# Scores of two heads at a time on the two row halves, parts split out of PSUM

## The chip, the cores and the metric

The kernel runs on one core of a Trainium2 chip. The metric is the device time of one execution in microseconds (us). TensorE is called PE in the profile, its weight loads PEld, VectorE DVE, ScalarE ACT, GpSimd POOL, and the queue of SyncE that issues most transfers SP.

## What is computed

One layer of a streaming encoder, for 1024 prompt rows and 64 sample rows (with a cache of 512 earlier rows). Cut to the part that matters:

```python
h = rmsnorm(x) * (1 + scale) + shift
p = split(h @ w_in)                       # a_q, a_k, a_v, a_z, indexer, b_q, b_k, b_v, b_z, gates
q, k = rmsnorm per head (64 wide), 8 query heads on 2 key heads, for branches A and B
# branch A: each query attends over its top-k keys (picked by an indexer), chunk causal
# branch B: sliding window of its own chunk of 64 and two before, with sinks
logits = q @ k.T / 8 + bias[rel]          # the unpicked ones at -1e30
out = softmax(logits) @ v
y = x + gate * ((sigmoid(g_a) * (out_a * silu(z_a) @ w_oa) + sigmoid(g_b) * (...)) @ w_out)
```

The tolerance asks for products of nearly fp32 quality: an operand is written as a high part of type fp32r and a low part (the rest), and products of the parts are summed.

## The kernel before

The kernel goes through an indexer, whose selection of keys keeps DVE busy until 527 us, beside it the input projection in pieces of 24 matmuls on PE (until 556.6 us), **the attention stage (556.6 to about 805 us)**, and the output projections.

The attention stage runs over 136 units `UNITS` (line 429). A unit is one head of one tile of 128 query rows in one branch: tiles 0 to 7 with 8 heads in branch A (128·(tile+1) keys) and 8 in branch B (256 keys, 128 in tile 0), then the sample tile with 4 and 4 units of 576 and 192 keys, each unit holding two heads of 64 rows. Heads are taken as 0, 4, 1, 5, ... (`HEADS`, line 427), so that two successive units read the two key heads. All engines run the same loop over steps `s` from -23 to 144, each with its own part, in program order:

- PE (lines 1891 to 1947): the products of unit `s` (line 1919; the mask of branch A is added by a matmul with a bf16 identity, line 1923), then the transposes of step `s` (`TP`, lines 472 to 488, issued at lines 1855, 1864, 1878), then, at odd `s`, the products with the values of units `s-5` and `s-4` (line 1945). Before the products of unit `u` it waits for `min_done >= u-1`: unit `u-2`, whose banks are written again, has been read. Unit `u` has banks `2(u%2)` and `2(u%2)+1`.
- DVE (1546 to 1628): FIN (the last product of a group of heads with z, 1577), then the reduction of unit `s` (1594: adds the bias, takes the minimum, writes PB; `min_done`), then its share of the step's evacuations from PSUM (`t_evac`, 542 to 596), reciprocals.
- ACT: its share of the evacuations, then the exponential of unit `s` (1299).
- POOL: NORM_AT (995 to 1010) multiplies q and k by the norm weights and scales, SPLIT_AT (1011 to 1032) makes high and low parts `QS` and `KS`, and ZR_AT multiplies by 1/denominator.

P transposes of unit `u` come at step `u+3` (units of over 256 keys, one group of up to four 128x128 transposes per 512 keys) or for two units together at an even step. `EV` (513 to 520) says who evacuates: for units of over 512 keys ACT the first half and DVE the second.

Before the change a head's q is one stack of 128 rows, high part on 64 rows and low part on the other 64, and the keys are two arrays whose rows hold the high part twice and the low part twice. A unit needs two fp32r matmuls of full height per 512 keys. The stacks come out of the transposes of `QS` and `KS`: per tile four groups Q and two groups K, each of four fp32r transposes; per block of the cache one more group of four (C), from `KSC`. Those of tile `tt` stand at steps 16(tt-1)+9 to +14.

Of the kernel before, what the change touches and what calls it, by code (L numbers as in the profile page):

```python
# [61 lines left out]
def build_program(nc, t):  # L62

    ctx = ExitStack()
    with ctx:
# [101 lines left out]
        KTA = at("KTA", [128, 2, 2, SEQ], F32R, 40960)  # L167
        KTAS = at("KTAS", [128, 2, 2, PAST + DEC], F32R, 57344)
        QKV = at("QKV", [128, 2, NAT_W], F32, WB)
        QS = at("QS", [128, 16, 2, HD], F32R, WB + 12288)  # L170
        KS = at("KS", [128, 4, 4, HD], F32R, WB + 20480)
        QT = [at("QT0", [128, 16, 128], F32R, WB + 24576), at("QT1", [128, 16, 128], F32R, WB + 65536)]
        QTP = at("QTP", [128, 16, DEC], F32R, WB + 24576)
        BTAP = at("BTAP", [128, 4, PAST + DEC], F32, 23552)
        BTBP = at("BTBP", [128, 4, WIN + DEC], F32, 121856)
        IDP = at("IDP", [DEC, 2, DEC], BF16, 66560)
        SINKP = at("SINKP", [128, 4], F32, 66816)
        NSINKP = at("NSINKP", [128, 4], F32, 66848)
        BT0 = at("BT0", [128, 8, 128], F32, WB + 65536)
        VA0 = at("VA0", [128, 128], F32, SCB + 18432)  # L180
        KTB = at("KTB", [128, 2, 2, SEQ], F32R, 102400)
        KTBS = at("KTBS", [128, 2, 2, WIN + DEC], F32R, 118784)
# [4 lines left out]
        XNB = at("XNB", [128, 20, HD], F32, XB + 8192)  # L187
        XG = at("XG", [128, 20, HD], F32, XB + 13312)
# [8 lines left out]
        KSC = at("KSC", [128, 2, 4, HD], F32R, SCB + 16384)  # L197
# [7 lines left out]
        ZST = [at(f"ZST{g}", [128, KD, GROUPS[g][1]], F32, (WB, WB + 12288, 98304)[g]) for g in range(3)]  # L205
# [99 lines left out]
        qkv_in = [sem(f"qkv_in{i}") for i in range(2)]  # L305
# [3 lines left out]
        qs_hi = sem("qs_hi")  # L309
        qs_lo = sem("qs_lo")  # L310
        k_out = sem("k_out")
        copy_out = sem("copy_out")
        cache_hi = sem("cache_hi")
        cache_lo = sem("cache_lo")
# [139 lines left out]

        def p_col(u, b):

            return 128 * (b + (u % 2) * ((unit_keys(u) + 127) // 128) * paired(u))
# [21 lines left out]
        for tt in range(NT):  # L479
            base = 16 * (tt - 1)  # L480
# [10 lines left out]
        EARLY_T = 4  # L491
        assert all(TQ[n][1] == ("Q", 0, n) for n in range(EARLY_T))
        PREP0 = {16 * (tt - 1): tt for tt in range(NT)}
        CACHE_STEP = {16 * (2 + i): i for i in range(5)}
        LOAD_AT, NORM_AT, SPLIT_AT = -7, -5, 2
# [16 lines left out]

        EV = []
        for q, (_, x) in enumerate(TQ):
            if x[0] == "P" and unit_keys(x[1]) > 512:
# [6 lines left out]
        def evacs(q):  # L522

            return EV[:q + 1].count("V"), EV[:q + 1].count("S")
# [9 lines left out]
        def wait_evac(eng, q):  # L534

            eng.wait_ge(tev_dve if EV[q] == "V" else tev_act, evacs(q)[EV[q] == "S"])
# [5 lines left out]
        def t_evac(eng, copy, x, done):  # L542
# [23 lines left out]
            elif x[0] == "Q":  # L566
                if x[1] == 1:
                    eng.wait_ge(min_done, 8)
                if x[1] >= 2:
                    eng.wait_ge(qk_pe, 16 * (x[1] - 1))  # L570
                r = rows_of(x[1])
                last = copy(QTP[:, 4 * x[2]:4 * x[2] + 4, :] if x[1] == SAMPLE else QT[x[1] % 2][:, 4 * x[2]:4 * x[2] + 4, :], src[:, :, 0:r])
# [9 lines left out]
            elif x[0] == "R":  # L582
# [4 lines left out]
            else:  # L587
                if x[0] == "C":
                    dst = KTAS[:, :, :, 128 * x[1]:128 * (x[1] + 1)] if x[1] < 4 else KTBS[:, :, :, 0:WIN]
                elif x[1] == SAMPLE:  # L590
                    dst = KTBS[:, :, :, WIN:WIN + DEC] if x[2] else KTAS[:, :, :, PAST:PAST + DEC]
                else:
                    dst = (KTB if x[2] else KTA)[:, :, :, tcols(x[1])]
# [482 lines left out]
        def _(act):  # L1076
# [183 lines left out]
            for s in range(S0, S1):  # L1260
# [25 lines left out]
                if s == 32:  # L1286
                    act.wait_ge(rest_in, 96)
# [757 lines left out]
```

## Time and profile before

| what | us |
|---|---|
| three runs | 996.74, 999.85, 999.96 (median 999.85) |
| the profiled execution | 1004.23 |
| its span in the trace | 1002.4 |
| PE busy | 949.6 (95%) |
| PE weight loads busy | 850.8 (85%) |
| DVE, ACT, POOL busy | 660.6, 398.4, 377.9 |

The page of the profile gives a busy share of each engine and, in forty slices, the clock that PE was granted. PE's clock has two levels, 1.2 and 2.4 GHz; the rows show them as 0.50 and 1.00. A busy PE is not yet a PE at its best, since matmuls overlap: below, the time from the start of one group to the start of the next is read rather than the duration. 82% of the chain that ended last is PE.

### The profile page before, as it was taken

How to read it: one execution, taken by the hardware profiler on the slowest of the kernel's cores; microseconds unless marked ns; L12 is line 12 of the kernel's file. 1: busy time of each engine (PE TensorE's matmuls, PEld its weight loads, DVE VectorE, ACT ScalarE, POOL GpSimd, SP SyncE). 2: the span in 40 equal slices, each digit the busy share in tenths (PEclk: the TensorE clock that was granted, in tenths of full speed). 3: DMA queues.
4: the chain of work that ended last, by engine and by line, in shares of the span. 5: the costliest groups of instructions: out<-in, count | busy, mean ns of one | idle time of the engine just before them, and what ended most of it. 6: DMA issues, size and time to landing. Idle time of an engine off the chain costs nothing.

```text
span 1002.4 us, 17554 instructions
## 1 busy us (share of the span) xinstructions
PE 949.6 (95%) x6431; PEld 850.8 (85%) x6431; DVE 660.6 (66%) x1378; ACT 398.4 (40%) x1178; POOL 377.9 (38%) x424
## 2 busy tenths in 40 slices
PE   4859999999999999999999898999999899999998
PEld 2558887888889999999999776788778599999998
DVE  6563366999999999999990476766665763331121
ACT  5664566454322322121211465666665622212100
POOL 0262124222243533121234376766630135536332
PEclk9989999999999999999999699999999899999999
DMA  9820013753461323232141834443325655524342
GB/s 323 310 76 22 25 39 111 218 170 106 146 203 65 112 81 109 76 115 70 62 145 52 258 107 129 119 120 109 106 62 143 198 160 178 154 77 152 109 132 74
DMA packets 110906, 125.85 MB, mean 126 GB/s; under 512 B 10969, under 2 KB 88153, under 8 KB 110698
## 3 DMA queue, kind: packets, MB, share of 16 engines
q1 hardware_dynamic: 100418, 113.77, 36.5%
q10 hardware_dynamic: 10408, 11.01, 3.6%
q8 instruction: 51, 0.84, 0.4%
q14 instruction: 29, 0.24, 0.1%
HBM read 94.96 MB, written 35.75 MB: 130 GB/s over the span
## 4 chain that ended last, share of the span: by engine, by line
PE 82%; issue 4%; POOL 4%; DMA 3%; DVE 3%; ACT 3%; SPq 1%; POOLq 0%; DVEq 0%; ACTq 0%
PE PS L1667 19%; PE PS L1669 19%; PE PS L1668 19%; PE PS L1945 6%; PE PS L1919 6%; PE PS L1855 4%; PE PS L1764 2%; PE PS L1878 2%; PE PS L1923 1%; POOL YO L1072 1%; PE PS L1728 1%; DMA XN<-in_x_prompt 1%; PE PS L1676 1%; DMA VB<-snat 1%; DMA URAW<-in_w_out 1%
## 5 line engine op out<-in xcount | busy, mean ns | idle before, releaser
L1667 PE MATMUL PS<-HH,WH 128*128 128x384 f32 (+1 forms) x576 | 188.8, 328 | 0.0
L1669 PE MATMUL PS<-HH,WL 128*128 128x384 f32 (+1 forms) x576 | 187.9, 326 | 0.0
L1668 PE MATMUL PS<-HL,WH 128*128 128x384 f32 (+1 forms) x576 | 187.7, 326 | 0.0
L1493 DVE MAX8 M<-SC 128x8 f32<-128x384 f32 (+3 forms) x210 | 174.8, 870 | 11.6 <-DVE SC L1498 11.0
L1498 DVE MATCH_REPLACE8 SC<-M,SC 128x384 f32<-128x384 f32 (+3 forms) x210 | 179.9, 864 | 0.0
L923 POOL TENSOR_TENSOR WL<-RAW,WH 128x512 fp32r<-128x512 f32 x72 | 93.9, 1309 | 159.2 <-ACT WH L1091 159.2
L1667 PEld LDWEIGHTS PS<-HH,WH 128*128 128x128 f32 x576 | 108.1, 188 | 3.7 <-issue 3.7
L1667 PE MATMUL PS<-WH,HH 128*128 128x512 f32 (+2 forms) x264 | 100.4, 380 | 8.7 <-DVE HL L1437 8.7
L1668 PEld LDWEIGHTS PS<-HL,WH 128*128 128x128 f32 x576 | 108.1, 188 | 0.0
L1669 PEld LDWEIGHTS PS<-HH,WL 128*128 128x128 f32 x576 | 108.1, 188 | 0.0
L1668 PE MATMUL PS<-WL,HH 128*128 128x512 f32 (+2 forms) x264 | 98.8, 374 | 0.0
L1669 PE MATMUL PS<-WH,HL 128*128 128x512 f32 (+2 forms) x264 | 98.7, 374 | 0.0
L1299 ACT ACTIVATE PB<-PB,NM 128x256 f32<-128x256 f32 (+9 forms) x136 | 86.2, 634 | 23.7 <-DVE NM L1594 22.6
L1225 ACT ACTIVATE STG<-PS 128x384 f32<-128x384 f32 (+1 forms) x48 | 22.7, 474 | 155.1 <-PE PS L1669 155.1
L1667 PE MATMUL PS<-UH,MH 128*128 128x256 f32 x256 | 72.6, 283 | 0.0
L1668 PE MATMUL PS<-UL,MH 128*128 128x256 f32 x256 | 72.5, 283 | 0.0
L1669 PE MATMUL PS<-UH,ML 128*128 128x256 f32 x256 | 72.3, 282 | 0.0
L1594 DVE CUSTOM_DVE_ANT_0 PB<-PS,BTA 128x256 f32<-128x256 f32 (+6 forms) x56 | 46.1, 823 | 34.0 <-PE PS L1923 23.9
L1855 PE MATMUL PS<-IDF,PB 128*128 128x128 f32 (+1 forms) x436 | 66.1, 281 | 0.6 <-ACT PT L563 0.6
L1667 PEld LDWEIGHTS PS<-WH,HH 128*128 128x128 f32 (+1 forms) x264 | 50.7, 192 | 17.6 <-POOL WL L923 8.5
L1667 PE MATMUL PS<-ZH,WOH 128*128 128x384 f32 (+1 forms) x192 | 63.2, 329 | 1.9 <-POOL WOL L1058 1.9
L1669 PE MATMUL PS<-ZH,WOL 128*128 128x384 f32 (+1 forms) x192 | 63.0, 328 | 0.0
(232 smaller groups left out, 1974.7 us busy)
## 6 DMA issues: line engine op xcount, KB each, us to landing
RAW<-in_w_all SPq DMA_DIRECT2D x72, 256.0 KB, 2.7
gz<-STG SPq DMA_DIRECT2D x48, 192.0 KB, 1.9
WADA<-in_w_ada SPq DMA_DIRECT2D x16, 512.0 KB, 12.0
snat<-STG SPq DMA_DIRECT2D x24, 256.0 KB, 2.0
QKV<-snat SPq DMA_DIRECT2D x8, 768.0 KB, 5.3
GT<-gz SPq DMA_DIRECT2D x32, 192.0 KB, 2.5
XN<-in_x_prompt SPq DMA_DIRECT2D x8, 512.0 KB, 6.1
btad<-bvd ACTq DMA_DIRECT2D x4, 1024.0 KB
```

Source lines behind the costliest of these rows:

```text
L923: nc.gpsimd.tensor_tensor(WL[c % 2][:, k, 0:cw], raw, WH[c % 2][:, k, 0:cw].bitcast(F32), ALU.subtract).then_inc(lo_done, 1)
L1225: nc.scalar.activation(STG[:, q % 3, 0:gn], bank(pbank(p))[:, 0:gn], ACT.Sigmoid).then_inc(piece_ev, 1)
L1299: nc.scalar.activation(PB[u % NPB][0:r, 0:nk], PB[u % NPB][0:r, 0:nk], ACT.Exp, scale=-1.0, bias=NM[0:r, br, h:h + 1], accum_out=DEN[0:r, ...
L1493: V.max(M8[0:r, a, :], w).then_inc(sel_step, 1)
L1498: V.match_replace(w, M8[0:r, a, :], w, TAKEN).then_inc(sel_step, 1)
L1594: V.tensor_tensor_reduce(out=PB[u % NPB][0:r, 0:nk], in0=v, in1=bias, scale=1.0, scalar=init, op0=ALU.add, op1=ALU.min, accum_out=NM[0:r, ...
L1667: T.matmul(out, wh, mh, start=first, stop=False)
L1668: T.matmul(out, wh, ml, start=False, stop=False)
L1669: return T.matmul(out, wl, mh, start=False, stop=last)
L1855: last = T.transpose(out[0:m, c:c + r], PB[v % NPB][0:r, 128 * b:128 * b + m], IDF[0:r, 0:r])
L1919: last = T.matmul(out, q, keys[:, kv, part, k0 + b:k0 + b + m], start=(part == 0), stop=(part == 1 and br == 1))
L1945: last = T.matmul(PS[half, 7, 128 * h:128 * h + r], v, PT[PSLOT[u + kv] % 3][0:m, p_col(u + kv, b):p_col(u + kv, b) + r], start=(b == 0), ...
```

## The change

1. Products. Two successive units, on key heads 0 and 1, are taken together. The transposed q of the even unit lies on rows 0 to 63 and that of the odd unit on rows 64 to 127, and so do the keys. Each unit has three matmuls of 64 rows per 512 keys (high·high, low·high, high·low), and the two units take turns; the masks follow for both. The pair `(s+1, s+2)` is issued at odd `s`, ahead of that step's transposes.
2. Banks. A unit of at most 512 keys has one bank, one of two that alternate. A unit of more has both, as before. `scores_free` gives what PE waits for before a pair.
3. Parts. q and k are transposed as they are, in fp32 (per tile two groups Q of four and one group K of two; one transpose per cache block). ACT copies PSUM into the high part (`split_high`), DVE subtracts it from PSUM into the low part (`split_low`). `QS`, `KS`, `KSC`, `XNB` and SPLIT_AT go away; POOL keeps NORM_AT, writing to two buffers `XX`.
4. Places. Transposes of tiles 0 and 1 move into the projection's last pieces (`EARLY_AT`); those of later tiles stand at steps 16(tt-1)+9, +11, +13. Buffers move; the loads of BT0 and QKV are arranged anew; the sample's mask and identity are padded with zeros to 128 rows.

```diff
+        def scores_of(u):
+
+            b = 2 * (u % 2)
+            if unit_keys(u) > 512:
+                return PS[:, b:b + 2, :].rearrange("p b n -> p (b n)")
+            return bank(b + u // 2 % 2)
+
+        def scores_free(u):
+
+            return u if max(unit_keys(u), unit_keys(u - 2) if u >= 2 else 0) > 512 else u - 2
...
-            for j in range(4):
-                TP[base + 9 + j].append(("Q", tt, j))
-            for j in range(2):
-                TP[base + 13 + j].append(("K", tt, j))
+            for n, x in enumerate((("K", tt, 0), ("Q", tt, 0), ("Q", tt, 1))):
+                TP[16 * (tt - 1) + 9 + 2 * n if tt >= 2 else 3 * tt + n - 14].append(x)
...
+        EARLY_AT = {NP - 6: (0, 1), NP - 5: (2,), NP - 2: (3, 4), NP - 1: (5,)}
...
+        def split_high(act, x):
+
+            act.wait_ge(tr_pe, TIDX[x] + 1)
...
+            for high, _, src in split_parts(x):
+                last = nc.scalar.copy(high, src)
+            last.then_inc(split_hi, 1)
+
+        def split_low(dve, x):
+
+            dve.wait_ge(split_hi, EV[:TIDX[x] + 1].count("L"))
+            for high, low, src in split_parts(x):
+                last = nc.vector.tensor_tensor(low, src, high.bitcast(F32), ALU.subtract)
+            last.then_inc(tev_dve, 1)
...
-                if 0 <= s < NU:
-                    u = s
+                if 0 <= s + 1 < NU and s % 2:
+                    first = s + 1
+                    tt, br, h = UNITS[first]
+                    nk = unit_keys(first)
...
-                    if u >= 2:
-                        pe.wait_ge(min_done, u - 1)
+                    if scores_free(first) > 0:
+                        pe.wait_ge(min_done, scores_free(first))
...
+                        for n, (pq, pk) in enumerate(((0, 0), (1, 0), (0, 1))):
+                            for u in (first, first + 1):
+                                half = slice(HD * (u % 2), HD * (u % 2) + HD)
...
+                                last[u] = T.matmul(scores_of(u)[:, b:b + m], q, keys[half, pk, k0 + b:k0 + b + m],
+                                                   start=(n == 0), stop=(n == 2 and br == 1))
+                    for u in (first, first + 1):
+                        if br == 0:
+                            ident = IDP[:].rearrange("p a n -> p (a n)") if tt == SAMPLE else IDB[:]
+                            for b in range(0, nk, 512):
+                                m = min(512, nk - b)
+                                last[u] = T.matmul(scores_of(u)[:, b:b + m], ident, MASK[:, MOFF[tt] + b:MOFF[tt] + b + m], start=False, stop=True)
+                        last[u].then_inc(qk_pe, 1)
```

## Rows read from the trace of the kernel before

**Rows 1.** Busy time by stretch: PE, PEld, DVE, ACT, POOL, then PE's clock, DMA.
```profile
560.50:581.00 20.50, 18.21 (x98) 14.89 (x97) 11.82 (x48) 9.49 (x38) 11.22 (x15) 0.50 0.88 269
...
611.20:615.10 3.90, 1.41 (x17) 1.20 (x18) 1.28 (x5) 1.11 (x5) 2.34 (x5) 1.00 0.33 74
615.10:618.60 3.50, 3.50 (x24) 3.20 (x26) 1.86 (x6) 1.86 (x5) 1.50 (x2) 0.51 0.58 217
618.60:785.80 167.20, 164.46 (x1510) 129.09 (x1507) 110.26 (x280) 105.88 (x262) 83.84 (x104) 1.00 0.40 114
785.80:789.20 3.40, 1.90 (x14) 1.30 (x13) 3.40 (x9) 2.39 (x8) 0.00 (x0) 1.00 1.14 317
789.20:792.60 3.40, 3.40 (x26) 2.36 (x24) 2.54 (x5) 2.14 (x6) 0.64 (x1) 0.51 0.79 205
```

**Rows 2.** Waits of PE, 556 to 805 us: total us, times, longest.
```profile
PE PS L1945 <- DVE PT L558: 2.6, 9, 0.4
PE PS L1878 <- POOL KS L1030: 2.5, 1, 2.5
...
PE PS L1945 <- ACT PT L558: 1.9, 6, 0.8
```

**Rows 3.** Instructions of line 1878, the transposes of Q and K parts.
```profile
L1878 PE MATMUL PS<-IDR,QS x144: 222/249/455, 543.1 to 772.2; 128*128 128x128 f32 x128, 64*128 64x64 f32 x16
...
L1878 PE MATMUL PS<-IDR,KS x72: 223/250/455, 557.1 to 774.9; 128*128 128x128 f32 x64, 64*128 64x64 f32 x8
```

**Rows 4.** Timeline of PE, tile 3 in branch B: start, us, line, operation.
```profile
620.05 0.47 PE L1919 MATMUL PS<-KTB,QT 128*128 128x256 f32 x2
620.36 0.46 PE L1878 MATMUL PS<-IDR,KS 128*128 128x128 f32 x4
620.75 0.66 PE L1945 MATMUL PS<-PT,VB 128*64 128x128 f32 x8
621.34 0.50 PE L1919 MATMUL PS<-KTB,QT 128*128 128x256 f32 x2
621.68 0.60 PE L1855 MATMUL PS<-IDF,PB 128*128 128x128 f32 x4
```

**Rows 5.** Timeline of PE, tile 7 in branch A.
```profile
753.05 1.97 PE L1945 MATMUL PS<-PT,VA 128*64 128x128 f32 x32
754.95 0.73 PE L1919 MATMUL PS<-KTA,QT 128*128 128x512 f32 x2
755.52 0.39 PE L1923 MATMUL PS<-MASK,IDB 128*128 128x512 bf16 x1
...
756.44 1.04 PE L1855 MATMUL PS<-IDF,PB 128*128 128x128 f32 x8
757.24 0.71 PE L1919 MATMUL PS<-KTA,QT 128*128 128x512 f32 x2
```

**Rows 6.** Timeline of PE, matmuls on column groups of 32 (line 1676).
```profile
44.82 1.07 PE L1676 MATMUL PS<-WADA,CSIL 128*32 128x256 f32 x16
45.82 0.42 PE L1667 MATMUL PS<-WH,HH 128*128 128x324 f32 x1
46.08 0.31 PE L1668 MATMUL PS<-WL,HH 128*128 128x324 f32 x1
```

**Rows 7.** Timeline of PE, a mask on 64 rows in the sample tile.
```profile
780.65 0.39 PE L1923 MATMUL PS<-MASK,IDP 64*128 64x512 bf16 x1
780.97 0.41 PE L1919 MATMUL PS<-KTAS,QTP 128*128 128x64 f32 x2
```

**Rows 8.** Reductions by keys (lines: busy us, mean ns), then a copy from DVE's timeline.
```profile
L1594 DVE CUSTOM_DVE_ANT_0 PB<-PS,BTA 128x1024 f32<-128x1024 f32 x8 | 9.8, 1224 | 7.4 <-PE PS L1923 5.4 <-issue 2.0
...
L1594 DVE CUSTOM_DVE_ANT_0 PB<-PS,BTA 128x640 f32<-128x640 f32 x8 | 6.6, 823 | 4.3 <-PE PS L1923 3.0 <-issue 1.3
...
748.01 0.69 DVE L563 COPY PT<-PS 128x512 f32<-128x512 f32 x1
```

**Rows 9.** PE's timeline where it waited for a reduction.
```profile
567.58 0.66 PE L1919 MATMUL PS<-KTB,QT 128*128 128x128 f32 x2 [2.04 <-DVE NM L1594]
```

More of the change, by code:

```diff
@@ L304, in build_program @@
         zt_in = [sem(f"zt_in{i}") for i in range(2)]
-        qkv_in = [sem(f"qkv_in{i}") for i in range(2)]
+        qkv_in = sem("qkv_in")
         rms_ready = sem("rms_ready")
@@ L490, in build_program @@
         TIDX = {x: q for q, (_, x) in enumerate(TQ)}
-        EARLY_T = 4
-        assert all(TQ[n][1] == ("Q", 0, n) for n in range(EARLY_T))
+        EARLY_T = 6
+        EARLY_AT = {NP - 6: (0, 1), NP - 5: (2,), NP - 2: (3, 4), NP - 1: (5,)}
+        assert all(TQ[n][1][0] in "KQ" and TQ[n][1][1] == n // 3 for n in range(EARLY_T))
         PREP0 = {16 * (tt - 1): tt for tt in range(NT)}
-        CACHE_STEP = {16 * (2 + i): i for i in range(5)}
-        LOAD_AT, NORM_AT, SPLIT_AT = -7, -5, 2
+        LOAD_AT, NORM_AT, STORE_AT = -7, -5, 2
         RD_AT, FIN_AT = ({GEND[g] + d: g for g in range(2 * NT)} for d in (1, 4))
@@ L1238, in _ @@
                     bias_table(j)
-                if c == NCH - 1 and j == 9:
-                    t_evac(act, nc.scalar.copy, TQ[1][1], tev_act)
+                for n in EARLY_AT.get(p, ()):
+                    split_high(act, TQ[n][1])
             def attention_high(q):
@@ L1291, in _ @@
                 for x in TP[s]:
-                    if EV[TIDX[x]] == "S" and TIDX[x] != 1:
+                    if split(x) and TIDX[x] >= EARLY_T:
+                        split_high(act, x)
+                    elif EV[TIDX[x]] == "S":
                         t_evac(act, nc.scalar.copy, x, tev_act)
@@ L1316, in _ @@
                     attention_high(2)
-                if s in CACHE_STEP:
-                    i = CACHE_STEP[s]
-                    if i >= 1:
-                        act.wait_ge(tr_pe, TIDX[("C", i - 1, 0)] + 1)
-                    for d in range(2):
-                        last = nc.scalar.activation(KSC[:, :, d, :], CK[:, i, :].rearrange("p (h d) -> p h d", h=2), ACT.Copy)
-                    last.then_inc(cache_hi, 1)
             act.wait_ge(pv_pe, NU // 2)
@@ L1885, in _ @@
                     ada_gate(GATE_AT[p])
-                for n in {NP - 4: (0, 1), NP - 2: (2, 3)}.get(p, ()):
+                for n in EARLY_AT.get(p, ()):
                     transposes(TQ[n][1])
@@ L1914, in _ @@
-                    kv = h // 2 if tt == SAMPLE else h // 4
+                        keys, k0 = (KTBS, 0) if tt == SAMPLE else (KT[:, 1], 128 * max(tt - 1, 0))
+                    last = {}
                     for b in range(0, nk, 512):
                         m = min(512, nk - b)
-                        out = PS[:, 2 * (u % 2) + b // 512, 0:m]
-                        for part in range(2):
-                            last = T.matmul(out, q, keys[:, kv, part, k0 + b:k0 + b + m],
-                                            start=(part == 0), stop=(part == 1 and br == 1))
-                        if br == 0:
-                            r = rows_of(tt)
-                            last = T.matmul(out, ident, MASK[0:r, MOFF[tt] + b:MOFF[tt] + b + m], start=False, stop=True)
```

217 lines of the change are left out of this document (92 added, 125 removed).

## The prediction

> **What bounds the kernel now.** I read the page first (PE is busy throughout, and most of the chain that ended last), then the busy time by stretch, PE's list of waits, and PE's and DVE's timelines. In the attention stage PE is the engine that counts: from 618.6 to 785.8 us it is busy 164.46 of 167.20 us at full clock, while DVE has 110.26 [rows 1]. What PE does there is the time; what DVE, ACT and POOL do is free as long as PE never waits. PE waits little: 2.5 us once for POOL's low parts of K, 2.6 and 1.9 us in fifteen waits for the copies ahead of the value products [rows 2]. Two things are to be kept in mind. After a stretch with 1.41 us of work in 3.90, the clock was 0.51 for the next 3.5 us, and after one with 1.90 us of work in 3.40 again; the start of the stage ran 20.50 us at 0.50 [rows 1].
>
> **Transposes: 12 us off PE, and 2 more by their place.** Before there are 144 and 72 of them [rows 3] and 20 for the cache, in groups of four. A group of four fp32r ones takes 620.75 - 620.36 = 0.39 us [rows 4]. After, a tile has ten in fp32. Of these the P transposes give the price: eight last 1.04 us and four 0.60, so one more costs 0.11 [rows 4, 5]. A tile goes from 6 x 0.39 = 2.3 to 10 x 0.11 = 1.1 us: 1.2 us x 9 tiles = 10.8, and the five cache groups from 0.39 to about 0.15: 1.2. Together 12.0; bounds 9 and 15. Tile 1's groups leave the stretch at half clock, where they cost double: another 2.3.
>
> **POOL, early start, copies: 8 us.** SPLIT_AT goes away, and the q and k of a tile are ready some ten steps before they are transposed. The 2.5 us wait goes, and with it the 3.5 us at half clock behind it, worth 1.7 [rows 1, 2]: 4.2. The value products now have a whole pair of products between the P transposes and themselves instead of one unit, which covers the 4.5 us of small waits; I take 3.5. The stage's first products start up to 2 us earlier, but DVE still waits for the same transfers there: 0.5. ACT's copies and DVE's subtractions replace as many casts of the same size, off the path: 0. Sum 8.2; bounds 5 and 10.
>
> **Products: 7 us, if the two halves overlap.** Nothing before runs on two row halves; the nearest rows are the column groups. Sixteen fp32 matmuls of 256 columns on groups of 32 take 45.82 - 44.82 = 1.00 us, 0.06 each, and 32 of 128 columns on two column halves 754.95 - 753.05 = 1.90, again 0.06 each, while a full-width fp32 transpose of 128 columns takes 0.11 [rows 5, 6]. Different groups of columns do run at the same time; I take the same for rows. But a change of shape has a price: the product after the column groups needs 0.26 us to the next, which itself needs about 0.15, and a 512-column mask on 64 rows is followed after 0.32 us where a full one takes about 0.23 [rows 6, 7]. I take 0.1 us for going in, 0.1 for going out and 0.1 for a weight load that cannot be hidden: 0.3 a pair. In tile 7 a unit takes 756.44 - 754.95 = 1.49 us [rows 5], a pair 2.98, with eight streams of products and four of masks. After: six of products, four of masks, ten of 0.235, plus 0.3: 2.65. Gain 0.33. In branch B a pair costs 0.34 + 0.31 = 0.65 [rows 4], after it 3 x 0.12 + 0.3 = 0.66: nothing. Over the four pairs of tiles 2 to 7 in A (gains 0.07, 0.11, 0.2, 0.24, 0.3, 0.33) that is 5 us, and 1.9 for the sample, whose masks no longer change the shape. Bounds: if the change of shape is free, 0.2 x 68 = 14 more, 21 us; if the halves do not overlap, three more streams per pair, some 27600 columns x 3 at 0.42 ns, a loss of 35 - 7 = 28 us.
>
> The Trainium skill, "TensorEngine Tiling (Array Packing)", section Tiling Modes, says that changing the tiling mode drains the engine, which speaks against this change and agrees with the 0.1 us of rows 6 and 7; by its Key Properties alone, that tiles load and multiply in parallel, without the drain, the sum would be the 21 us.
>
> **The new wait: 38 us lost, most of it in tiles 4 to 7.** Units of over 512 keys fill both banks, and a pair fills all four. So `scores_free` makes PE wait for the reduction of both units of the pair before. Queued behind the wait on PE are the new pair, the step's transposes and the value products. DVE does the second unit's reduction only after its copy of the step before, and that copy waits for transposes which PE issues right ahead of the wait. So at each such wait PE stands for: the tail of the last transpose and hand-overs, 0.37 us (0.27 for a matmul's duration less its 0.11, and the rest between engines); a copy, 0.69 at full size [rows 8] and smaller where the second half of the keys is; and a reduction, 0.82 (640 keys) to 1.22 us (1024) [rows 8]. Such a wait for DVE is in the trace once, 2.04 us [rows 9], for another reason. Per tile there are five: the first behind branch B's copy and short reduction, about 1.5; the second, with no copy between but two reductions in a row against 1.3 us of PE's work, 0.6 in tile 4 to 1.3 in tile 7; the third 0.37 + 0.69 + reduction, 1.9 to 2.3; the fourth with FIN's 0.69 us in front as well, 2.3 to 3.2; the fifth 2.1 (with a cache block's split behind the copy) to 2.3. Tile 4: 8.4, tile 5: 9.2, tile 6: 9.9, tile 7: 10.6, the sample tile, where DVE is late anyway, 2: together 40. As PE and DVE will slip against each other a little in DVE's favour, I take 38; bounds 25 and 45. Units of at most 512 keys wait two units back and lose nothing.
>
> The same page of the skill, section Restrictions and Gotchas, warns that row tiling increases PSUM pressure and that different row tiles need different banks; this is the pressure that takes the second set of banks away here, and by it too the wait would stand.
>
> **The clock: 14 us.** Sixteen of these waits are of 1.5 us or more, in stretches of 5 to 9 us. Idle time of 1.5 us in 3.4 was followed by 3.4 us at half clock twice [rows 1]. Such a stretch costs up to 1.7 us. I take half of the sixteen: 8 x 1.7 = 14; bounds 0 and 27 (every wait), and more if the clock stays low as it did at the start.
>
> **The sum** against the profiled execution's 1004.2 us (span 1002.4): -12.0 - 2.3 - 8.2 - 6.9 + 38 + 14 = +22.6. The median of the runs is 999.85, 4.4 below the profiled one; I put the difference on the median: 1022.
>
> **Rivals.**
> (a) *The wait, but no loss of clock.* For it: 5 to 6 us of dense work lie between the waits in tiles 6 and 7. Against it: rows 1. 999.85 + 8.6 = 1008.
> (b) *The row halves do not overlap* (the change then doesn't do what it says). For it: no row shows two row halves; against it, the column groups of rows 5 and 6. PE has 35 us more: 1057.
> (c) *Faster.* DVE works ahead: the reductions and copies slip into PE's own transposes and value products, and the drain costs nothing. The place is the five waits per tile; it decides from a loss of under 29 us with the clock kept (my gains of 29.4), or of under 43 with products 14 us cheaper. With waits of 1 us each, 22 us, and free changes of shape: 999.85 - 43 + 22 = 979; with one of the two, about 993. Against it: DVE's order, in which the copy stands ahead of the reduction, is fixed by the program.
> (d) *The clock stays low* through tiles 4 to 7, as in 560.5 to 581: some 60 us of work there double in part, 1060 to 1075.
>
> **Chances.** Forecast (waits and part of the clock, 1012 to 1040) 0.50; (a) 0.15; (b) 0.08; (c) 0.17; (d) 0.10. The range 998 to 1052 leaves out most of (c), half of (b) and (d). A measurement of this kernel can tell about 0.3% from no change, 3 us. Faster by more 0.17, within it 0.05, slower by more 0.78.
>
> **What would show it.** In the trace after: the two units' matmuls start nearly together and a tile 7 pair takes about 2.65 us from its first product to the next transposes (4 if the halves do not overlap); the list of waits has PE's products waiting for DVE's reduction (L1594's successor) for some 35 to 40 us in about 22 waits of 0.6 to 3 us; line 1878's successor has 95 matmuls; no wait for POOL; the busy time by stretch shows PE at some 75% in tiles 4 to 7 with dips of the clock right behind waits. I am wrong if the waits sum to under 25 us, if the clock never dips between 640 and 790 us, or if pairs in branch B get cheaper by over 0.1 us.

## The result

The changed kernel takes 1042.41 us in the median of four runs (1038.16 to 1047.35), against 999.85 before: 1.0435 times as long, 95% interval 1.0385 to 1.0486. The prediction was 1022 with a range of 998 to 1052, and slower at 0.78. The profiled execution took 1041.89 us, with a span of 1040.1; before it was 1004.23 and 1002.4.

TensorE's line of the page, first part (busy us, share of the span, instructions):

```profile
PE 947.2 (91%) x6451; PEld 833.0 (80%) x6462; DVE 655.6 (63%) x1384; ACT 394.7 (38%) x1171; POOL 306.0 (29%) x306
```

TensorE's busy time is 2.4 us less than before (949.6), the time in which it does nothing went from 1002.4 - 949.6 = 52.8 to 1040.1 - 947.2 = 92.9 us. So the 37.7 us of span are 40.1 us of standing still less 2.4 of work, and the 2.4 are themselves a difference between work saved and a lower clock, as shown below.

Waits of PE in the kernel after, 540 to 850 us (us in total, times, longest), which answer to [rows 2]:

```profile
PE PS L1913 <- DVE NM L1588: 46.1, 25, 6.2
...
PE PS L1942 <- DVE ATS L1571: 1.6, 1, 1.6
PE PS L1942 <- DVE PT L598: 1.4, 3, 0.7
```

Line 1913 is the pair's products, NM is what VectorE's reduction (line 1588) writes. The wait for GpSimd of [rows 2] is gone, and waits for the reductions have come in its place: 46.1 us in 25 waits, where before there were 2.3 us in two.

Busy time by stretch in the kernel after (columns as in [rows 1]: PE, PEld, DVE, ACT, POOL, PE's clock, DMA):

```profile
640.00:642.30 2.30, 1.14 (x12) 1.10 (x12) 1.01 (x5) 1.20 (x4) 2.22 (x3) 1.00 0.46 116
642.30:645.70 3.40, 3.06 (x17) 1.83 (x16) 0.91 (x3) 0.00 (x0) 0.86 (x2) 0.50 0.22 77
694.90:696.90 2.00, 1.13 (x12) 0.98 (x12) 0.81 (x2) 0.67 (x2) 0.00 (x0) 1.00 0.75 175
696.90:700.30 3.40, 3.40 (x20) 2.32 (x18) 0.48 (x2) 0.91 (x2) 1.45 (x2) 0.50 0.68 251
...
640.00:792.50 152.50, 116.10 (x1038) 85.84 (x1046) 72.58 (x189) 71.04 (x169) 29.93 (x26) 0.92 0.27 79
816.40:819.80 3.40, 1.05 (x12) 0.64 (x9) 3.34 (x2) 0.68 (x2) 0.00 (x0) 1.00 1.02 343
819.80:830.00 10.20, 6.31 (x35) 4.92 (x36) 6.23 (x14) 3.25 (x8) 0.00 (x0) 0.50 0.63 164
```

In tiles 4 to 7 PE is busy 116.10 of 152.50 us, 76%, where before it was 164.46 of 167.20 [rows 1], and right behind a wait the clock is at half for 3.4 us: twice in these rows, eight times between 640 and 796. Over the whole span PE has 49.3 us at half clock before and 78.5 after, and is busy in 41.9 and 67.2 of them. If all work takes twice as long at half clock, the 25.3 more are worth 12.6 us (an upper bound, since not every group in these stretches takes twice as long); without them the busy time would have fallen by up to 15.0.

How one wait arises, in tile 7: PE's timeline, then VectorE's (start, duration, instruction; in brackets the idle time before it and who ended it):

```profile
768.35 1.65 PE L1913 MATMUL PS<-KT,QT 64*128 64x512 f32 x12 [1.43 <-DVE NM L1588]
769.93 1.04 PE L1920 MATMUL PS<-MASK,IDB 128*128 128x512 bf16 x4
770.90 0.66 PE L1942 MATMUL PS<-PT,VB 128*64 128x128 f32 x8
771.49 0.66 PE L1851 MATMUL PS<-IDF,PB 128*128 128x128 f32 x4
774.07 1.80 PE L1913 MATMUL PS<-KT,QT 64*128 64x512 f32 x12 [1.92 <-DVE NM L1588]
```

```profile
770.58 1.23 DVE L1588 CUSTOM_DVE_ANT_0 PB<-PS,BTA 128x1024 f32<-128x1024 f32 x1 [1.29 <-PE PS L1920]
...
772.18 0.69 DVE L598 COPY PT<-PS 128x512 f32<-128x512 f32 x1 [0.38 <-PE PS L1851]
772.79 1.22 DVE L1588 CUSTOM_DVE_ANT_0 PB<-PS,BTA 128x1024 f32<-128x1024 f32 x1
```

The pair's first reduction is over at 771.81. The second has its scores since the last mask product, but in VectorE's order a copy stands ahead of it, and that copy needs the transposes that PE issues at 771.49. So the chain is transposes, copy, reduction, pair: 772.18, 772.79, 774.01, 774.07. PE stands for 1.92 us.

The largest single wait is in the sample tile. VectorE there, and PE at the end of it:

```profile
816.62 3.35 DVE L1613 RECIPROCAL RDX<-DEN 128x512 f32<-128x512 f32 x1
819.89 0.69 DVE L1588 CUSTOM_DVE_ANT_0 PB<-PS,BTAP 128x576 f32<-128x576 f32 x1
...
820.51 0.69 DVE L598 COPY PT<-PS 128x512 f32<-128x512 f32 x1
821.12 1.75 DVE L1537 TENSOR_TENSOR ZL<-ZST,ZH 128x1536 fp32r<-128x1536 f32 x1
822.78 0.75 DVE L1588 CUSTOM_DVE_ANT_0 PB<-PS,BTAP 128x576 f32<-128x576 f32 x1
```

```profile
823.69 0.95 PE L1913 MATMUL PS<-KTBS,QTP 64*128 64x192 f32 x6 [6.24 <-DVE NM L1588]
```

A reciprocal of 3.35 us stands ahead of both reductions that this pair needs, and a copy and a low part of 1.75 us between the two. Before, VectorE had the same reciprocal and low part there, but a unit waited only for the reduction of two units back, and PE had no wait for a reduction in the sample tile; its waits for copies there, between 784 and 789 us, come to 2.3 us.

Last, the two things that the pair was to bring, products on row halves and cheap transposes:

```profile
757.47 0.62 PE L1913 MATMUL PS<-KT,QT 64*128 64x256 f32 x6
...
758.01 0.66 PE L1868 MATMUL PS<-IDF,XX 128*128 128x128 f32 x4
...
758.60 0.66 PE L1942 MATMUL PS<-PT,VB 128*64 128x128 f32 x8
```

A pair of branch B takes 758.01 - 757.47 = 0.54 us from start to start, against 0.65 before [rows 4]; a pair of tile 7 in branch A 770.90 - 768.35 = 2.55 us, against 2.98 [rows 5]. In both the matmuls of the two halves start within 16 ns of each other. Four fp32 transposes take 758.60 - 758.01 = 0.59 us, against 0.39 for four of fp32r [rows 4].

The pair has a price that does not show in its own time: the group ahead of it takes longer until the next one starts. Four P transposes ahead of full-height products (before), and ahead of half-height ones (after):

```profile
589.41 0.60 PE L1855 MATMUL PS<-IDF,PB 128*128 128x128 f32 x4
589.76 0.48 PE L1919 MATMUL PS<-KTB,QT 128*128 128x256 f32 x2
```

```profile
630.50 0.66 PE L1851 MATMUL PS<-IDF,PB 128*128 128x128 f32 x4
631.09 0.62 PE L1913 MATMUL PS<-KT,QT 64*128 64x256 f32 x6
```

That is 0.35 us against 0.59. Counted with it, a pair of branch B costs 0.13 us more than before and not 0.11 less, and a pair of tile 7 gains 0.2 us and not 0.43.

### The profile page after: what moved, and what is told of

Its sections match the earlier page's. It is cut to its first block and busy times, and to the rows that moved or that the text cites. A ratio compares the mean times of both kernels' runs of the same rounds, so it can differ in the third digit from the quotient of the medians.

```text
span 1040.1 us, 17431 instructions
## 1 busy us (share of the span) xinstructions
PE 947.2 (91%) x6451; PEld 833.0 (80%) x6462; DVE 655.6 (63%) x1384; ACT 394.7 (38%) x1171; POOL 306.0 (29%) x306
## 5 line engine op out<-in xcount | busy, mean ns | idle before, releaser
L1913 PE MATMUL PS<-KT,QT 64*128 64x256 f32 (+3 forms) x480 | 58.9, 365 | 37.5 <-DVE NM L1588 37.4
L1913 PEld LDWEIGHTS PS<-KT,QT 64*128 64x128 f32 x480 | 40.9, 203 | 53.2 <-DVE NM L1588 27.5
L1851 PE MATMUL PS<-IDF,PB 128*128 128x128 f32 (+1 forms) x436 | 75.7, 307 | 0.1
L1048 POOL TENSOR_TENSOR ATS<-ATS,RB 128x512 f32<-128x512 f32 x15 | 19.1, 1275 | 170.1 <-DMA RB<-rdd 170.1
L1851 PEld LDWEIGHTS PS<-IDF,PB 128*128 128x128 f32 (+1 forms) x436 | 52.3, 153 | 18.1 <-issue 13.3
```

The source lines that it names most:

```text
L1048: nc.gpsimd.tensor_tensor(z, z, RB[:, :, 0:r], ALU.mult).then_inc(zr_done, 1)
L1851: last = T.transpose(out[0:m, c:c + r], PB[v % NPB][0:r, 128 * b:128 * b + m], IDF[0:r, 0:r])
L1913: last[u] = T.matmul(scores_of(u)[:, b:b + m], q, keys[half, pk, k0 + b:k0 + b + m], start=(n == 0), stop=(n == 2 and br == 1))
```

## The experiments

Each kernel was run beside the kernel before on the same chip, whose median was 1000.27 us (first four), 1001.62 (next four), 1002.3 (next two) and 1000.96 (last two). The ratios are to that. None leaves out part of the computation.

### x2_pairs_full: the order without the rest

```
-                if 0 <= s < NU:
-                    u = s
+                for u in (s + 1, s + 2) if 0 <= s + 1 < NU and s % 2 else ():
...
-                    if u >= 2:
-                        pe.wait_ge(min_done, u - 1)
+                    if u % 2 == 0 and scores_free(u) > 0:
+                        pe.wait_ge(min_done, scores_free(u))
...
-                        out = PS[:, 2 * (u % 2) + b // 512, 0:m]
+                        out = scores_of(u)[:, b:b + m]
```

> The kernel before with one edit: the two units of a pair are issued together at the odd step, ahead of the transposes, into the changed kernel's score banks and with its wait for both reductions; products at full height and the old way of making parts stay. Theory (order and wait cost what the change lost, the rest of it gains): TensorE waits for VectorE's reductions for 35 to 50 us as in the changed kernel (46.1), gets 1.2 GHz in 6 to 10 more stretches of 3.4 us, and the time is 1050 us (1040 to 1068), above the changed kernel's 1042 by what its fewer transposes, shorter products and the lost wait for POOL save there. Rival (the loss lies in the parts made from PSUM on ScalarE and VectorE or in the half-height products): at most 10 us over the time before, under 1010.

Measured: 1048.1 us, ratio 1.0462 (1.0416 to 1.0507). Waits of PE, 540 to 850 us:

```profile
PE PS L1929 <- DVE NM L1605: 37.3, 24, 2.7
```

The theory holds. The order and its wait alone, with the products and parts of the kernel before, make it slower by as much as the whole change does, 1.0462 against 1.0435. Its span is 1047.6 us, with PE busy 963.8: 31.0 us more of standing still and 14.2 more of busy time. It has 81.9 us at half clock and is busy in 72.0 of them, 30.1 more than before, which is worth up to 15.0: the clock alone can make up the 14.2. Against this kernel the change has 16.6 us less busy time (947.2) and 9.1 more standing (92.9 - 83.8). So the parts made from PSUM and the half-height products together do save work, some 14 us without the clock (busy at half in 4.8 us less, worth up to 2.4), and 9.1 of it are lost again in waits; in the sample tile alone the pair that stood 6.24 us there stands 1.06 here. How the 14 us divide between transposes and products this run does not show.

### x1_reduce_first and x6_reduce_behind_issue: VectorE's order

In x1_reduce_first:

```
-                if 0 <= s < NU:
-                    u = s
+                for u in (s, s + 1) if 0 <= s < NU and s % 2 == 0 else ():
```

In x6_reduce_behind_issue the same, with the waits for the bias tables moved along:

```
+                for u in (s + 1, s + 2) if 0 <= s + 1 < NU and s % 2 else ():
```

> The changed kernel with one edit: VectorE makes both reductions of a pair one after the other at the even step, ahead of that step's copies. Theory (the new wait is made by VectorE's order: reduction, copy or low part, reduction, and TensorE waits for the second): in the changed kernel the waits of line 1913 for the reductions are 46.1 us (x25); both reductions of tile 7 last 2 x 1.23 us and begin when the first mask product ends, and TensorE has some 4.8 us of transposes and value products before the next pair, so they fall under 12 us, the stretches at 1.2 GHz between 640 and 790 us from eight to two or fewer, and with about 35 us of wait and 10 us of clock gone the time is 990 us (980 to 1003). Rival (VectorE as a whole, or the five score buffers, is the bound): the wait moves to the transposes, which then wait for copies that VectorE makes later; the waits of line 1851 grow by as much as those of line 1913 lose, and the time stays within 10 us of 1042.

> The changed kernel with one edit: VectorE makes both reductions of a pair at the odd step that issues the pair, ahead of that step's copies too, not at the even step after it (1021.1 us, waits for reductions 30.2 us). Theory (what was left there is VectorE's queue again: a copy or the product into ATS, 0.69 us, which itself waits for TensorE's transposes, stands ahead of the first reduction): the waits of the last two pairs of a tile fall (1.44 and 2.05 us in tile 7), those of the first two, whose cover on TensorE is only 1.3 us of work on short units, stay; 15 to 22 us of waits, and 1008 us (998 to 1015). Rival (from here the five score buffers hold the second reduction until the transposes of the even step): waits of 28 us or more, 1017 to 1026.

Measured: x1_reduce_first 1021.09 us, ratio 1.0187 (1.0141 to 1.0234); x6_reduce_behind_issue 1020.03, ratio 1.0193 (1.0153 to 1.0233). Waits of PE in x1_reduce_first:

```profile
PE PS L1912 <- DVE NM L1587: 30.2, 21, 4.0
```

and in x6_reduce_behind_issue:

```profile
PE PS L1912 <- DVE NM L1580: 18.2, 17, 1.4
PE PS L1941 <- DVE PT L598: 5.0, 5, 2.6
PE PS L1867 <- DVE QT L575: 4.5, 6, 0.8
PE PS L1941 <- DVE ATS L1588: 3.3, 8, 1.6
```

VectorE's order is a cause: half of the loss goes when the reductions change place and nothing else. But the first expectation was 990 and was missed by 31 us: the waits fell by 16 us, not by 35. What is left is seen in x1_reduce_first, second pair of tile 7, VectorE and PE:

```profile
756.31 1.22 DVE L1587 CUSTOM_DVE_ANT_0 PB<-PS,BTA 128x1024 f32<-128x1024 f32 x1 [1.31 <-PE PS L1919]
...
758.03 1.23 DVE L1587 CUSTOM_DVE_ANT_0 PB<-PS,BTA 128x1024 f32<-128x1024 f32 x1 [0.48 <-PE PS L1850]
```

```profile
756.63 0.66 PE L1941 MATMUL PS<-PT,VB 128*64 128x128 f32 x8
757.22 0.66 PE L1850 MATMUL PS<-IDF,PB 128*128 128x128 f32 x4
759.31 1.66 PE L1912 MATMUL PS<-KT,QT 64*128 64x512 f32 x12 [1.44 <-DVE NM L1587]
```

Where the short units of branch B are followed by long ones, PE has only 1.2 us of work behind the issue of a long pair, and VectorE two reductions of 1.2 us. No order of VectorE covers that. (The 0.48 us ahead of the second reduction are a score buffer that is not yet free, as x12_six_buffers shows.) In x6_reduce_behind_issue the waits for reductions came out as forecast (18.2 us, against 15 to 22), yet the time is the rival's: the copies and low parts, now behind the reductions, have become waits of 5.0, 4.5 and 3.3 us, above all in the short stages and the sample tile, and the start of the stage has 30.7 us at half clock instead of 23.9.

### x4_copy_act: the copy to ScalarE

```
-                EV.append("SV"[x[2]])
+                EV.append("SS"[x[2]])
```

> The changed kernel with one edit: ScalarE instead of VectorE copies the second part of a unit's transposes in units of over 512 keys. Theory (the copy of 0.69 us, 0.49 in the mean, stands between the two reductions on VectorE and is a term of the wait): the 16 pair waits of tiles 4 to 7 (1.8 us each in the mean, 35.1 with the B pairs) shrink by up to 0.7 each where a copy stood before the second reduction, 6 to 11 us in sum, and one to four stretches at 1.2 GHz go: 1032 us (1024 to 1040). Rival (what TensorE waits for is the start of the first reduction, not VectorE's queue): no change in the waits, and the exponentials, behind one more copy of 0.58 us a unit on ScalarE, come later: 1042 to 1055.

Measured: 1048.4 us, ratio 1.0479 (1.0434 to 1.0523). The waits for reductions fell only from 46.1 to 42.0 us, the half clock rose from 78.5 to 86.9, and the time is not better than the changed kernel's. The forecast of 1032 was wrong, and the edit did not do what it was to do. `EV` gives the groups that it does not name to whichever of the two engines has fewer. With more copies on ScalarE, it gave VectorE those of the short units: in 640 to 800 us VectorE has no copy of a long unit left (31 before the edit), and of the short units' full-size copies (line 598) 14 in place of 8.

The waits ahead of the pairs of tile 7 show both sides: 1.72, 1.43, 1.92, 2.65 and 2.02 us in the changed kernel, 1.57, 1.92, 1.92, 2.05 and none here. Where a short unit's copy came in between the two reductions (the second) the wait grew by 0.5 us, where it stayed (the third) nothing changed, and where a long unit's copy left (the fourth and fifth) it fell. So the copy is a term of the wait, and this run does not say what a kernel without any copy there would gain.

### x3_no_turns: do the halves have to take turns?

```
                         for n, (pq, pk) in enumerate(((0, 0), (1, 0), (0, 1))):
-                            for u in (first, first + 1):
...
+                        for u in (first, first + 1):
+                            for n, (pq, pk) in enumerate(((0, 0), (1, 0), (0, 1))):
```

> The changed kernel with one edit: the three products of the first unit go before the three of the second, so that the two row halves don't take turns. Theory (the two halves run side by side only where neighbouring products are on different halves): a pair of tile 7 took 1.58 us for 12 products of 512 columns, which is 6 x 0.26; one after the other but for the three borders they take 2.0 to 2.6. Summed over 36 blocks of 128 keys x 4 pairs, at 0.05 to 0.13 us a block and pair, 7 to 19 us, and 3 to 9 for the B pairs and the sample tile: 1057 us (1050 to 1070). Rival (the engine overlaps the halves whatever the order, or the columns don't bound these products): within 4 us of 1042.

Measured: 1044.68 us, ratio 1.0425 (1.0373 to 1.0476), the changed kernel's own 1.0435. The same pair of tile 7:

```profile
776.52 1.66 PE L1913 MATMUL PS<-KT,QT 64*128 64x512 f32 x12 [1.92 <-DVE NM L1588]
```

Its twelve products start two by two as before, 0 to 11 ns apart, although three of one half are issued ahead of three of the other. The rival is right: with three products of one half ahead of three of the other, the order of issue does not matter to the overlap.

### x8_one_by_one, x10_long_one_by_one, x7_own_waits: other ways out of the wait

x8_one_by_one issues each unit alone at its own step; x10_long_one_by_one does so for units of over 512 keys and issues the others in pairs at the even step; x7_own_waits keeps place and pairs, but gives each long unit its own wait.

```
-                if 0 <= s + 1 < NU and s % 2:
-                    first = s + 1
+                for pair in (((s,),) if 0 <= s < NU else ()):
+                    first = pair[0]
...
-                    if scores_free(first) > 0:
-                        pe.wait_ge(min_done, scores_free(first))
...
+                        free = max(unit_keys(us[0]), unit_keys(us[0] - 2) if us[0] >= 2 else 0) > 512
+                        if us[-1] - 1 - 2 * (not free) > 0:
+                            pe.wait_ge(min_done, us[-1] - 1 - 2 * (not free))
```

The first added line is another one in x10_long_one_by_one (the first below), and in x7_own_waits, where the pair stays `(s + 1, s + 2)` at odd `s`, the loop over `us` is (the second):

```
+                for pair in (() if not 0 <= s < NU else ((s,),) if unit_keys(s) > 512 else ((s, s + 1),) if s % 2 == 0 else ()):
...
+                    for us in ((pair[0:1], pair[1:2]) if nk > 512 else (pair,)):
```

> The changed kernel without its pairs: each unit is issued alone at its own step, as in the kernel before, with half-height products; parts, transposes, VectorE's order stay. Theory (the parts made from PSUM are sound and save what was forecast; half-height products alone cost a third product each): waits for reductions under 8 us, no stretch at 1.2 GHz between 640 and 785; against the time before, transposes -14, POOL's wait and the start -8, and the third product, 0.215 us per 512 columns and unit, +15.5 for the A units, +6.4 for the B units, +1.3 for the sample tile: 1000 us (992 to 1010). Rival (the parts' work on ScalarE and VectorE costs TensorE waits of its own): over 1012.

> The changed kernel with units of over 512 keys issued one by one at their own steps and shorter ones in pairs at the even step of the first, where the banks allow it without waiting for the pair before. Theory (pairs gain where two banks for each half are to be had, and cost where they are not): as with all units alone, less the overlap kept in the B pairs (6.4 us) and in the A pairs of tiles 0 to 3 (10 blocks x 4 pairs x 0.133 = 5.3 us), plus one wait of 0.5 to 1 us at the first B pair of tiles 4 to 7: 990 us (982 to 1002), under the time before. Rival (issued at the even step, the pair leaves the odd unit's reduction too late and the short pairs wait as well): 1005 to 1015.

> The changed kernel with one edit: in units of over 512 keys each unit of a pair has its own wait for its own bank's reduction, its products and mask products going ahead of those of the other unit; place and VectorE's order stay. Theory (half of the loss is that the first unit waits for a reduction that only the second needs): the first unit starts 1.9 us earlier, the second's wait is covered by 6 products of 0.22 us and two mask products; waits fall from 46 to 12 to 22 us, the loss of overlap gives back 0.133 us for each block of 128 keys and pair, 26 blocks x 4 pairs, 14 us, and five to eight stretches at 1.2 GHz go, 8 to 13 us: 1017 us (1008 to 1028). Rival (TensorE overlaps the halves even so, as it did when only the products' order was changed): 1003 to 1008.

Measured: x8_one_by_one 1061.83 us, ratio 1.059 (1.0552 to 1.0628); x10_long_one_by_one 1027.11, ratio 1.0245 (1.0205 to 1.0284); x7_own_waits 1038.99 to 1058.47 in four runs that spread too far for a ratio. All three were forecast far too fast. One reason is common to them. Two units of x8_one_by_one, one short and one of 1024 keys:

```profile
784.66 0.61 PE L1915 MATMUL PS<-KT,QT 64*128 64x256 f32 x3
785.21 0.66 PE L1868 MATMUL PS<-IDF,XX 128*128 128x128 f32 x4
```

```profile
794.20 1.65 PE L1915 MATMUL PS<-KT,QT 64*128 64x512 f32 x6
795.78 0.60 PE L1922 MATMUL PS<-MASK,IDB 128*128 128x512 bf16 x2
```

Three products of one half take 785.21 - 784.66 = 0.55 us and six 1.58 us: just what a pair with twice as many takes (0.54 and 1.58). I had priced a product alone at 0.215 us; it costs 1.58 / 6 = 0.26 (the second starts 0.33 us after the first, the others 0.23 apart), and the group ahead takes longer besides, as above. The overlap of the halves is thus complete, and it is worth 1.58 us in a pair of tile 7, not 0.133 us for each of eight blocks, 1.06. In x8_one_by_one the waits for reductions are gone from the list, and PE's busy time is 1012.4 us, 62.8 more than before.

Up to 32 us of this is the clock: PE is busy at half clock for 105.7 us, before for 41.9. Busy time by stretch in x8_one_by_one:

```profile
558.60:562.00 3.40, 3.27 (x20) 2.51 (x20) 1.69 (x10) 2.91 (x8) 0.00 (x0) 0.99 0.73 212
562.00:643.90 81.90, 81.73 (x349) 55.38 (x349) 32.21 (x117) 29.61 (x101) 21.97 (x19) 0.50 0.44 130
643.90:841.80 197.90, 192.06 (x1548) 144.24 (x1562) 111.22 (x289) 107.52 (x262) 36.69 (x31) 1.00 0.33 96
```

The stage starts at half clock in every one of these kernels, before for 20.5 us [rows 1], here for 81.90, though PE is busy 81.73 of them. In x7_own_waits 20.5 us at half clock begin at 642.7, with PE busy 19.9 of them.

Waits do not explain these stretches. That of x8_one_by_one begins after 3.40 us in which PE was busy 3.27, and goes on although PE hardly stands still. x10_long_one_by_one has 37.5 us at half clock at the start of the stage, where its units are short and still issued in pairs, though at the even step. What decides how long the clock stays low is open.

In x7_own_waits the waits did fall, to 22.3 us, the upper end of the 12 to 22 forecast, and PE stands still 68.1 us in place of 92.9. But it is busy 972.6 us, 25.4 more than in the changed kernel (the lost overlap, in tile 7 alone 4 pairs x 1.58 us), at the same 78.5 us of half clock: the lost overlap took the whole gain away. x10_long_one_by_one is the best of the three; its waits are for copies, since the even step leaves less work between a pair's transposes and its value products:

```profile
PE PS L1944 <- DVE PT L598: 12.0, 16, 1.6
PE PS L1944 <- ACT PT L598: 4.3, 8, 0.8
PE PS L1915 <- DVE NM L1588: 3.0, 2, 1.8
```

### x11_three_orders and x12_six_buffers: pairs at no loss

```
+        REDUCE_AT = {}
+        for u in range(NU):
+            e = u - u % 2
+            REDUCE_AT.setdefault(e - 1 if unit_keys(e) > 512 else e if UNITS[u][0] >= 3 and UNITS[u][1] else u, []).append(u)
...
-                if 0 <= s < NU:
-                    u = s
+                for u in REDUCE_AT.get(s, ()):
```

and for x12_six_buffers a sixth buffer PB, in the region that the keys' parts of branch A had:

```
-        PB = [at(f"PB{i}", [128, 1024], F32, o) for i, o in enumerate((XB, XB + 4096, SCB, SCB + 4096, off[0] + 4096))]
+        PB = [at(f"PB{i}", [128, 1024], F32, o) for i, o in enumerate((XB, XB + 4096, SCB, SCB + 4096, off[0] + 4096, 53248))]
```

> The changed kernel with VectorE's reductions placed by what the banks allow: units of over 512 keys behind the issue of their pair (odd step), the short units of tiles 3 to 7 both at the even step, those of tiles 0 to 2 and the long of none as in the changed kernel. Theory (stage by stage the best of the three orders adds up): to unit 64 85 us as changed, the long stages of tiles 4 to 7 15.4, 16.9, 18.7 and 20.6 us as measured with the reductions behind the issue, the short ones 14.0, 15.2, 16.4 and 17.1 as measured with both at the even step, less 0.5 to 1.3 each for the shorter first wait of the next tile, the rest as before: 1004 us (998 to 1010), 13 to 18 under the two orders alone (1021, 1020). Rival (the stages only pass their debt on: what a long stage saves, the copies behind it lose): 1013 to 1020.

> The same with a sixth score buffer in the place that the keys' parts left free. Theory (in the first pairs of a long stage the second reduction waits 0.48 us for the transposes that free the fifth buffer): two waits of 1.0 to 1.4 us a tile shrink by up to 0.5 each, 3 to 4 us in sum with the sample tile: 1001 us (995 to 1007), 1 to 5 us under the five-buffer form. Rival (the 0.48 us is not the buffer, or the exponential behind it is late as well): within 1 us of the five-buffer form.

Measured: x11_three_orders 1007.88 us, ratio 1.0059 (1.004 to 1.0078); x12_six_buffers 1001.52, ratio 0.9994 (0.9978 to 1.0009). Waits of PE for the reductions in the one and in the other:

```profile
PE PS L1916 <- DVE NM L1591: 19.8, 17, 1.4
```

```profile
PE PS L1916 <- DVE NM L1591: 13.3, 17, 1.4
```

Both theories hold: the times are within their ranges. The orders add up in the sum; the stages one by one are not compared here. The fifth buffer was what held the second reduction: one more buffer takes 6.5 us off the waits and 6.4 off the time, more than the 1 to 5 forecast. With pairs kept, the 42 us are gone, and the kernel is level with the one before. PE's busy time in x12_six_buffers is 940.5 us, 9.1 less than before, and 61.0 us are spent standing still, 8.2 more: what the change saves in work, what is left of the waits takes.

### x13_sample_order and x14_sample_wo

```
+        RD_AT[GEND[2 * SAMPLE - 1] + 2] = RD_AT.pop(GEND[2 * SAMPLE - 1] + 1)
...
-                if s == U8 + 2:
+                if s == U8 + 6:
                     dve.wait_ge(qk_pe, U8 - 8)
                     attention_low(0)
```

and for x14_sample_wo besides:

```
-            attention_high(3)
             act.wait_ge(oraw_in[1], 16)
             nc.scalar.activation(WOH[1][:], ORAW[:, 1, :, :], ACT.Copy).then_inc(ow_hi, 1)
+            attention_high(3)
```

> The kernel with six buffers (1001.5) and two moves on VectorE in the sample tile: the reciprocal into RDX (3.35 us) from step 129 to 130, behind that step's copy, and the low part of ZH (1.74 us) from step 130 to 134. Theory (TensorE's wait of 2.65 us there is for a copy queued behind the reciprocal): the copy ends 2 us earlier, the wait falls under 1 us, of which about 1 comes back when the transposes of RDX wait for the later reciprocal; 1000 us (998 to 1002). Rival (VectorE's whole load bounds the sample tile): within 0.7 us of 1001.5.

> The same, and ScalarE makes the second block of WOH (1.04 us) ahead of the two activations into ZH (2.9 us) instead of behind them. Theory (TensorE waits 1.9 us for WOL, which GpSimd makes from it in 2.4 us): the wait falls under 0.5 us and nothing waits for ZH, 24 products of the first output column being ahead of it; 1.5 us under the version without the move, 998 to 1000. Rival (the second group's ZL, made on VectorE from the later ZH, becomes the wait): no gain.

Measured: x13_sample_order 1001.52 us, ratio 1.0005 (0.9983 to 1.0026); x14_sample_wo 1002.85, ratio 1.0018 (0.9998 to 1.0038). Neither gains anything that can be told. In x13_sample_order the wait of 2.65 us for the copy is gone. These are there, of which the one for WOL was in x12_six_buffers too:

```profile
PE PS L1946 <- ACT PT L608: 2.0, 1, 2.0
PE PS L1667 <- POOL WOL L1063: 1.9, 1, 1.9
PE PS L1860 <- DVE PT L610: 1.6, 1, 1.6
```

The copy's wait went on to the next copies: the one of 2.0 us was 0.7 in x12_six_buffers, the one of 1.6 is new. The wait of 1.9 us for WOL is in the list of x14_sample_wo unchanged: it stands at 825 us, some 25 us behind the moved block, for a later block of WOL than the one that was moved. That expectation rested on a row read by its name and not by its time.

## Why the prediction was right, and where its steps were off

**The new wait** was the forecast's main term and the right one: 38 us in tiles 4 to 7 and the sample tile, bounds 25 and 45, and 43.8 measured. The idle times ahead of the pairs sum to 8.0, 8.4, 9.0 and 9.7 us in tiles 4 to 7, against 8.4, 9.2, 9.9 and 10.6 forecast, and the chain of transposes, copy and reduction is the one in the timeline above; x2_pairs_full shows that the order alone brings it. The sample tile was mis-sized: 2 us forecast, 8.6 measured. The prediction said only that VectorE is late there anyway and left out that the reciprocal of 3.35 us and ZL's 1.75 stand ahead of the second reduction. The other 2.3 us of waits for reductions are at the start of the stage and were there before.

**The clock** was right in kind and in size: 14 us forecast, from half of sixteen waits. There are eight stretches of 3.4 us between 640 and 796, with PE busy in 25.9 us of them, worth up to 13.0. That the count came out exactly is luck in part: between 640 and 799 us x3_no_turns has eight such stretches as well, but x4_copy_act, with waits only 4 us shorter, has 23.9 us at half clock (seven) and x2_pairs_full 20.5 (six). With the 1.7 and 2.3 us that the forecast took off elsewhere, the clock was to cost 10 us in the whole, against up to 12.6.

**The work saved** was over-sized: 12.0 us for transposes and 6.9 for products, 18.9 together, against up to 15.0 measured (2.4, and up to 12.6 behind the clock). The transposes of q, k and the cache, each group counted to the start of the next, take 24.7 us before and 12.7 after: 12.0 us saved, where 14.3 were forecast with tile 1's place at half clock. The step that was off is the price. I multiplied ten by 0.11 us, the price of one more in a row, 1.1 us a tile. But they go in groups of four, four and two between other shapes: after, four take 0.59 us and two (588.48 to 588.85) 0.37 where a group of another shape follows.

**The products** came out cheaper than forecast in their own time, 2.55 us a pair in tile 7 (2.65) and 0.54 in branch B (0.66), but the 0.3 us a pair for the change of shape was not too much: 0.24 us of it stand in the P transposes ahead (0.59 us for four, 0.35 before), where the forecast did not look. In branch B the pair with its way in takes 0.54 + 0.24 = 0.78 us, against 3 x 0.12 for the bare products: 0.42 for the change of shape. So B pairs lose 0.1 us where I had nothing, and tile 7 gains 0.2 where I had 0.33. That most of this is the change of shape, and not the order, is seen in x2_pairs_full, where the same four transposes ahead of a full-height pair take 0.41 us (625.35 to 625.76): 0.18 of the 0.24. The row halves overlap, so rival (b) is out. The page "TensorEngine Tiling (Array Packing)" of the Trainium skill, section Tiling Modes, says that tiles load and multiply in parallel; x3_no_turns and x8_one_by_one agree with it in more than the forecast used, since a unit alone costs as much as two together.

**POOL and the small waits**: the wait of 2.5 us and the dip behind it are gone as forecast, and the fifteen small waits of 4.5 us [rows 2] shrank to a few. But 6.5 us of standing still were to be saved in all, and 3.7 were: a wait of 1.6 us for ATS is new, and so are 2.4 us in eleven gaps between a pair's products and its masks, for which the profile shows no releaser.

**Against the sum**: 31.5 us of standing still forecast, 40.1 measured (5.8 more in the new waits, 2.8 less saved); 8.9 us less busy time forecast, 2.4 measured (3.9 less work saved, 2.6 more for the clock). All four misses have the same sign, 15 us together. The other 5 of the 20 between 1022 and 1042 come from the 4.4 us that the forecast took off because the profiled execution before was above its median: after the change the profiled one was not (1041.89 against 1042.41). The measured time lies in the upper part of a wide range, 998 to 1052, that also held "no change".

Rival (a) is out since the clock fell, (c) since VectorE does not work ahead, and (d) since no stretch in tiles 4 to 7 stayed at half clock for more than 3.4 us. What (c) said against itself, that the order on VectorE is fixed by the program, was the cause of about half of the loss (x1_reduce_first, x6_reduce_behind_issue); with that order set stage by stage and a buffer more (x12_six_buffers) the kernel is level with the one before, not at the 979 to 993 of (c).

## What to carry to other kernels

When a step is made to wait for two results instead of one, write down what stands between the two on the engine that makes them, and what of that needs the waiting engine itself; one copy of 0.7 us there, itself waiting for TensorE's transposes, closed the loop here. And when such a copy is moved, look whether a rule that balances the engines puts another in its place, as in x4_copy_act. A pair that fills every bank needs as much other work behind it as both its consumers take, at each place of the loop, also where short units are followed by long ones. If a wait is at the price of a buffer, count the buffers first: one more was worth 6.4 us here. And read the price of a group also from the group ahead of it: the pair of branch B looked 0.11 us cheaper and was 0.13 dearer.

## What the runs showed of the hardware

- Products on 64 rows that go to the two row halves run wholly beside each other: 12 products of 512 columns in 1.58 us as a pair, 6 of one half alone in 1.58 too. Whether they are issued in turns or three by three makes no difference (ratio 1.0425 against 1.0435).
- A group of four fp32 transposes takes 0.35 us to the start of full-height products and 0.59 us to the start of half-height ones (0.41 and 0.59 in the same order of work, x2_pairs_full and the changed kernel): the price of the change of shape stands ahead of it.
- Half-height products of one half alone start 0.23 us apart at 512 columns in x8_one_by_one. In branch B a pair of six half-height products takes 0.54 us, and the four full-height ones of the same pair in x2_pairs_full 0.55 (608.52 to 609.07): at 256 columns the half-height form saves nothing.
- In x8_one_by_one PE's clock stayed at half for 81.9 us with PE busy 81.73 of them, and then was at full for 197.9 us with 192.06 busy. The eight short stretches at half clock of the changed kernel each began behind a wait; this long one began after 3.40 us with PE busy 3.27.
